# A decoder step with a mixture of experts: expert rows are added into a DRAM table of tokens instead of being stored by slot and gathered

**Profiler page.** How to read it: one execution, slowest core, us unless ns; L and a number is a source line. 1 busy time by engine, 2 the same in 40 slices (tenths; PEclk the granted TensorE clock), 3 DMA queues, 4 the chain that set the end, 5 groups by cost and what they waited for, 6 DMA issues and landing times.

```text
span 875.1 us, 13573 instructions
## 1 busy us (share of the span) xinstructions
PE 713.0 (81%) x3990; PEld 624.9 (71%) x3991; DVE 467.6 (53%) x620; ACT 313.2 (36%) x536; POOL 154.9 (18%) x218
## 2 busy tenths in 40 slices
PE   3799999799999999669999923898999998998000
PEld 2699996699998998558888822777788877887000
DVE  4611142744745746654233267687866778753355
ACT  4421211331434223512212104466665567642111
POOL 2400000020020110100000003022232222211574
PEclk9999998789999998679999955899999999999555
DMA  7621034104134000262010108779988889932574
GB/s 240 119 63 44 25 105 120 44 6 121 49 108 134 24 24 1 73 226 89 25 48 24 48 2 289 239 251 379 356 285 264 290 283 364 339 140 96 198 263 144
DMA packets 77624, 129.95 MB, mean 149 GB/s; under 512 B 17827, under 2 KB 50867, under 8 KB 77573
## 3 DMA queue, kind: packets, MB, share of 16 engines
q1 hardware_dynamic: 67588, 93.25, 32.8%
q0 software_dynamic: 10000, 36.25, 11.5%
HBM read 99.37 MB, written 31.17 MB: 149 GB/s over the span
## 4 chain that ended last, share of the span: by engine, by line
PE 51%; issue 28%; DVE 6%; POOL 6%; DMA 4%; ACT 2%; POOLq 0%; DVEq 0%; ACTq 0%; SPq 0%
PE banks L930 43%; PE banks L1179 2%; DMA b_w_raw<-in_w_up_dram 2%; POOL b_crs L594 2%; PE banks L1136 1%; POOL b_last_flat L657 1%; PE banks L920 1%; DVE b_el L1634 1%; POOL b_rstd L553 1%; POOL b_pair_i L653 1%; POOL b_at_r L590 1%; PE banks L1127 1%; DMA b_mixedT<-xn_rows,b_tok_i 1%; DMA b_last_flat<-y_slots,b_pair_i 1%; DVE b_pTs L1249 1%
## 5 line engine op out<-in xcount | busy, mean ns | idle before, releaser
L930 PE MATMUL banks<-b_xTh,b_wl 128*128 128x344 f32 x432 | 142.4, 330 | 0.7 <-DVE b_xTl L1256 0.7
L930 PE MATMUL banks<-b_xTl,b_wh 128*128 128x344 f32 x432 | 139.9, 324 | 0.0
L930 PE MATMUL banks<-b_xTh,b_wh 128*128 128x344 f32 x432 | 139.7, 323 | 0.0
L930 PE MATMUL banks<-b_eh,b_xgl 128*128 (+1 forms) x208 | 86.2, 414 | 11.6 <-DVE b_el L1634 7.5
L930 PEld LDWEIGHTS banks<-b_xTh,b_wl 128*128 128x128 f32 x432 | 83.0, 192 | 4.3 <-issue 3.4
L930 PE MATMUL banks<-b_eh,b_xgh 128*128 (+1 forms) x208 | 83.3, 401 | 0.0
L930 PE MATMUL banks<-b_el,b_xgh 128*128 (+1 forms) x208 | 83.2, 400 | 0.0
L930 PEld LDWEIGHTS banks<-b_xTl,b_wh 128*128 128x128 f32 x432 | 83.0, 192 | 0.0
L930 PEld LDWEIGHTS banks<-b_xTh,b_wh 128*128 128x128 f32 x432 | 82.9, 192 | 0.0
L717 ACT COPY b_hcb<-banks 128x344 f32<-128x344 f32 x36 | 16.0, 445 | 147.3 <-PE banks L930 147.3
L930 PE MATMUL banks<-b_w_oh,b_mix_l 128*128 128x512 f32 x144 | 59.2, 411 | 5.0 <-DVE b_mix_l L1484 2.6
(11 more groups left out here) (289 smaller groups left out, 1392.3 us busy)
## 6 DMA issues: line engine op xcount, KB each, us to landing
b_w_raw<-in_w_gate_dram SPq DMA_DIRECT2D x32, 512.0 KB
y_slots<-b_mixedT POOLq DMA_DIRECT2D x25, 512.0 KB
y_slots<-b_v_tok SPq DMA_DIRECT2D x16, 512.0 KB, 5.5
b_w_raw<-in_w_up_dram SPq DMA_DIRECT2D x16, 512.0 KB
b_junk<-in_w_up_dram SPq DMA_DIRECT2D x16, 512.0 KB
b_gf<-in_w_down_dram SPq DMA_DIRECT2D x16, 512.0 KB, 6.3
b_mixedT<-in_w_down_dram SPq DMA_DIRECT2D x16, 512.0 KB, 7.8
b_w_raw<-in_w_in_dram SPq DMA_DIRECT2D x14, 512.0 KB
```

Source lines behind the costliest of these rows:

```text
L930: mm = pe.matmul(out, lhs[:, c, 0:n], rhs(c), start=c == 0 and x == 0, stop=c == chunks - 1 and x == 2)
```

**Old kernel.**

| | us |
|---|---|
| median of 3 runs | 878.38 (873.88 to 880.18) |
| span of the profiled execution (no other time of it is given) | 875.1 |
| its mean granted TensorE clock | 0.903 of full speed |
| projection, attention and convolution | 0 to 380 |
| output projection, norm, routing scores | 380 to 520 |
| placing, first gathers and weights | 520 to 571 |
| expert stage, first to last tile store | 571 to 809 |
| the end: gathers, sum, norm, stores | 809 to 875.1 |

**Task.**

```python
x = x + mixed @ w_out
xn2 = rmsnorm(x, norm2_g).reshape(n * t, D_MODEL)
x = x + hierarchical_moe(xn2, ...)        # each token: the 2 best of the 4 experts of its group
# inside: act = silu(xt @ w_gate[e]) * (xt @ w_up[e]) * gates[:, e];  out = sum over e of act @ w_down[e]
y = rmsnorm(x, final_g)
```

**Patch.** The DRAM tensor `y_slots` (4,096 rows) gives way to `acc_rows`: one row per token and 128 spare rows behind them (`NT` = 1,032 to `NT + P`). In the norm stage SP stores each residual tile `x2` into `acc_rows`, ahead of the store of its normed tile. In the expert stage POOL's `tile` copies the token numbers of tile u to `to_i[k]`, waits until the accumulate of tile u-1 has landed, and adds the 128 rows of `y_sb[k]` to the rows of their tokens by one indirect DMA with an add. Slots in use within one tile have different tokens, since a tile belongs to one expert; neighbouring tiles may share tokens, and the wait keeps them apart.

An unused slot now points to a spare row of its own, `NT + p`: the table product carries token number minus `NT` minus p (`tok_off`, one DVE operation more; `row_f` and `token_no` hold the parts), and `NT + p` is added when it is read out. `xn2_rows` gets 128 spare rows too. Two stores of zeros fill the spare rows in place of the 16.

At the end SP waits for all accumulates, loads the nine tiles of `acc_rows` to `acc` (which lies where the weights of the experts were), ACT, POOL and DVE norm them in place, and SP stores them. There are no gathers, no additions, and no buffers that are used twice.

```diff
-    xn2_d = nc.dram_tensor("xn2_rows", [NT, D], F32, kind="Internal").ap()
-    y_d = nc.dram_tensor("y_slots", [SLOT_TILES * P, D], F32, kind="Internal").ap()
+    xn2_d = nc.dram_tensor("xn2_rows", [NT + P, D], F32, kind="Internal").ap()
+    acc_d = nc.dram_tensor("acc_rows", [NT + P, D], F32, kind="Internal").ap()
...
-                for x in range(FILL // 4):
-                    sp.dma_start(y_d[ds((i * (FILL // 4) + (LEAST_TILES + x)) * P, P), :].rearrange("p (c f) -> p c f", c=KC), zeros).then_inc(y_filled, 16)
-            for x in range(FILL // 4):
-                at = (SLOT_TILES - FILL // 4 + x) * P
-                sp.dma_start(y_d[at:at + P, :].rearrange("p (c f) -> p c f", c=KC), zeros).then_inc(y_filled, 16)
+            for rows in (xn2_d, acc_d):
+                sp.dma_start(rows[NT:NT + P, :].rearrange("p (c f) -> p c f", c=KC), zeros).then_inc(spare_zeroed, 16)
...
             def store_xn2(t, k):
+                n = rows_of(t)
+                sp.wait_ge(x2_ready, t + 1)
+                rows = x2[0:n, t, :] if isinstance(t, int) else x2[:, ds(t, 1), :].rearrange("p o d -> p (o d)")
+                sp.dma_start(acc_d[cols(t), :], rows).then_inc(x2_stored, 16)
                 sp.wait_ge(xn2_ready, t + 1)
                 sp.dma_start(xn2_d[cols(t), :], xn2[k][0:rows_of(t), :]).then_inc(xn2_stored[k], 16)
...
+            for k in range(2):
+                stored = sp.value_load(plan[0:1, PL_STORED + k:PL_STORED + k + 1], min_val=8 * LEAST_TILES, max_val=8 * SLOT_TILES)
+                sp.wait_ge(y_stored[k], stored)
+                sp.sem_inc(sp_held, 1)
+            for t in range(ALLT):
+                sp.dma_start(acc[0:rows_of(t), t, :], acc_d[cols(t), :]).then_inc(acc_in[t], 16)
+            for t in range(ALLT):
+                dst = y_sample[:, 0, :] if t == TILES else y_prompt[0][cols(t), :]
                 sp.wait_ge(out_ready, t + 1)
-                sp.dma_start(dst, out_rows[k][0:n, :]).then_inc(out_stored[k], 16)
+                sp.dma_start(dst, acc[0:rows_of(t), t, :]).then_inc(out_stored, 16)
...
-            def tile(u, k):
+            def tile(u, k, before_it):
 
                 gather_x(u + 3, 1 - k)
+                pool.tensor_copy(to_i[k][:, :], slot_tok[:, col(u)]).then_inc(to_staged, 1)
+                if before_it is not None:
+                    pool.wait_ge(y_stored[1 - k], before_it)
+                    pool.sem_inc(pool_held, 1)
                 pool.wait_ge(y_left_ready, u + 1)
                 pool.wait_ge(y_right_ready, u + 1)
+                pool.wait_ge(to_staged, u + 1)
                 pool.sem_inc(pool_held, 1)
-                pool.dma_start(y_d[cols(u), :], y_sb[k]).then_inc(y_stored[k], 16)
+                pool.indirect_dma_start(acc_d, at_row(to_i[k][:, :]), y_sb[k], None, compute_op=ALU.add).then_inc(y_stored[k], 16)
...
-            for k in range(LB):
-                gather_pair(k, k, P)
-            with pool.Fori(0, ALLT // LB - 2) as i:
-                for k in range(LB):
-                    rstd3(i * LB + k)
-                    gather_pair(i * LB + (k + LB), k, P)
...
+            with pool.Fori(0, TILES) as t:
+                rsqrt(2, t, ms3_ready, eps3_added, rstd3_ready, P)
+            rsqrt(2, TILES, ms3_ready, eps3_added, rstd3_ready, NS)
...
+            for t in range(ALLT):
                 n = rows_of(t)
-                act.wait_ge(x3_ready, t + 1)
-                squares(2, t, x2[0:n, t, :] if isinstance(t, int) else x2[:, ds(t, 1), :].rearrange("p o d -> p (o d)"), junk, ms3_ready, n)
+                act.wait_ge(acc_in[t], 16)
+                squares(2, t, acc[0:n, t, :], junk, ms3_ready, n)
...
+            dve.tensor_tensor(tok_off[:, :, :], token_no[:, :].unsqueeze(1).broadcast_to([P, 2, ALLT]), row_f[:, :, :],
+                              ALU.subtract).then_inc(tok_off_ready, 1)
...
-            dve.tensor_copy(slot_tok[:, 0:PLANNED], bank[:, 2, 0:PLANNED]).then_inc(slots_ready, 1)
+            dve.tensor_scalar(slot_tok[:, 0:PLANNED], bank[:, 2, 0:PLANNED], iota_p[:, 0:1], None, ALU.add).then_inc(slots_ready, 1)
...
+            for t in range(ALLT):
                 n = rows_of(t)
                 dve.wait_ge(rstd3_ready, t + 1)
+                dve.scalar_tensor_tensor(out=acc[0:n, t, :], in0=acc[0:n, t, :], scalar=rstd[2][0:n, col(t)], in1=gf[0:n, :],
                                          op0=ALU.mult, op1=ALU.mult).then_inc(out_ready, 1)
```

More of the change, by code:

```diff
@@ L244, in hybrid_layer_step @@
         last = ExitStack()
-        last_flat = alloc(last, "last_flat", [P, 3 * LB * D])
+        acc = alloc(last, "acc", [P, ALLT, D])
         last.close()
@@ L288, in hybrid_layer_step @@
         tok_i = [alloc(second, f"tok_i{i}", [P, 1], I32) for i in range(2)]
-        pair_i = [[alloc(second, f"pair_i{i}_{j}", [P, 1], I32) for j in range(2)] for i in range(LB)]
+        to_i = [alloc(second, f"to_i{i}", [P, 1], I32) for i in range(2)]
         second.close()
@@ L313, in hybrid_layer_step @@
         spare = carve(D)
-        pair_rows = [[last_flat[:, (2 * i + j) * D:(2 * i + j + 1) * D] for j in range(2)] for i in range(LB)]
-        out_rows = [last_flat[:, (2 * LB + i) * D:(2 * LB + i + 1) * D] for i in range(LB)]
         const_made, const_in, late_const_in = sem("const_made"), sem("const_in"), sem("late_const_in")
@@ L582, in _ @@
             iota(iota_row[:, :], [[1, P]], 0, 0)
[L583 removed]
+            iota(iota_p[:, :], [[0, 1]], NT, 1)
             iota(steps128[:, :], [[P, ALLT]], 0, 0)
[L585 removed]
+            iota(token_no[:, :], [[P, ALLT]], -NT, 1)
             assert made.n == CONST_ALL, made.n
@@ L640, in _ @@
             tiles_used = pool.value_load(plan[0:1, PL_TILES:PL_TILES + 1], min_val=LEAST_TILES, max_val=SLOT_TILES)
-            with pool.Fori(0, LEAST_TILES // 2) as i:
+            pool.wait_ge(x2_stored, 16 * ALLT)
+            tile(0, 0, None)
+            tile(1, 1, 16)
+            with pool.Fori(1, LEAST_TILES // 2) as i:
                 for k in range(2):
-                    tile(i * 2 + k, k)
+                    tile(i * 2 + k, k, i * 16 + 16 * k)
             with pool.Fori(LEAST_TILES // 2, SLOT_TILES // 2) as i:
@@ L1738, in _ @@
                         dve.sem_inc(dve_held, 1)
-            def add_pair(t, k, arrived):
-                n = rows_of(t)
-                dve.wait_ge(pair_gathered[k], arrived)
-                st.then(dve.tensor_tensor(x2_of(t), x2_of(t), pair_rows[k][0][0:n, :], ALU.add))
-                dve.tensor_tensor(x2_of(t), x2_of(t), pair_rows[k][1][0:n, :], ALU.add).then_inc(x3_ready, 1)
-            def last_norm(t, k, free):
+            dve.wait_ge(gf_in, 16)
+            for t in range(ALLT):
                 n = rows_of(t)
                 dve.wait_ge(rstd3_ready, t + 1)
-                if late(t, LB):
-                    dve.wait_ge(out_stored[k], free)
-                dve.scalar_tensor_tensor(out=out_rows[k][0:n, :], in0=x2_of(t), scalar=rstd[2][0:n, col(t)], in1=gf[0:n, :],
+                dve.scalar_tensor_tensor(out=acc[0:n, t, :], in0=acc[0:n, t, :], scalar=rstd[2][0:n, col(t)], in1=gf[0:n, :],
                                          op0=ALU.mult, op1=ALU.mult).then_inc(out_ready, 1)
-            dve.wait_ge(gf_in, 16)
-            add_pair(0, 0, 32)
-            add_pair(1, 1, 32)
-            last_norm(0, 0, 0)
-            add_pair(2, 2, 32)
-            last_norm(1, 1, 0)
-            for i in range(1, ALLT // LB):
-                for k in range(LB):
-                    t = i * LB + k
-                    add_pair(t, k, i * 32 + 32)
-                    last_norm(t - 1, (t - 1) % LB, (t - 1) // LB * 16)
-            last_norm(ALLT - 1, LB - 1, (ALLT - 1) // LB * 16)
 CONST_ALL = 28
```

53 lines of the change are left out of this document (9 added, 44 removed).

**After the run.** The kernel now needs 2.6% less time.

| | before | changed |
|---|---|---|
| time, median | 879.28 us (4 runs, 873.88 to 880.25) | 857.68 us (4 runs, 849.32 to 858.12) |
| ratio | | 0.974 [0.969, 0.979] |
| span of the profiled execution | 875.1 | 856.0 (its time: 857.81) |
| start to the first tile's write | 570.83 | 575.51 |
| expert stage, first write to last | 237.84 | 248.42 |

The kernel is 2.6% faster. Of the 19.1 us that the span lost, the end gave 34.4, the expert stage took 10.6 back, and 4.7 more had gone before it began. The table's three parts of before follow from the earlier trace rows; two more profiles of before have an end of 67.9 and 68.0 us and a stage of 238.6 and 237.1, so the end may have given 1.5 us more than this pair of profiles shows. The windows of the changed kernel, in the columns of the earlier trace rows: the stage, the end, and a tile of the stage with little traffic.

The account below looks back on a forecast made before the run. POOL's gathers were taken to bound the end, and only what reaches PE to count in the expert stage. 875.1 - 33.6 + 9.4 + 0.2 = 851.1 us of span, 3.3 more for the median: 854, range 845 to 869.

Parts of the forecast that it names:

- The end: After the last expert tile's write: gathers and additions vanish, loads, norm and stores remain; 66.4 to 32.8 us, -33.6.
- the slow roots of before: End: if every POOL root cost what the slow ones do, 2.5 us per tile, the gain is 7 us less.
- a rival: End bound by POOL's roots, 861 us; against it, only one DVE operation per tile left beside them; within the forecast's spread.
- The expert stage: Accumulates replace 25 stores and read 0.52 MB more each; +9.4 us, bounds 0 and 19.
- 7 saturated tiles: Expert stage: seven windows with a DMA share of 0.95 or more, where 1.35 us of extra reading cannot hide; 9.4 us.
- The new wait: Expert stage, POOL: accumulate u waits for u-1 to land, 8.8 us against an interval of 9.9; priced at 0.
- the mark that I had set: Expert stage: POOL before the accumulate must wait for DVE's half tile; if for the accumulate's landing, the chain rules.
- The cover of 2.4 us for the gather: Expert stage: slack of the gather behind the accumulate before PE turns its rows; holds only if accumulates do not slip.
- The turning point: Expert stage: from an accumulate landing time L of 11.3 us on, the kernel is slower than before.
- The rival's line: Chain of accumulates sets the pace: stage grows 24 x (L - 9.9), L the landing; chance 0.20 above 11.3, 0.13 for 10.4 to 11.3.
- Intervals: Expert stage, between accumulates: 9.4 to 9.5 us in ordinary tiles, 13 to 14 in saturated ones.
- Everything else: Before the expert stage: zero stores gone and nine residual stores added, nothing; one DVE operation before the one-hot table, +0.2 us.

Follow-up runs that it names:

- the run with grouped roots: Changed kernel with POOL's roots at the end taken for 1, 2, 3, 2 and 1 token tiles at a time: 849.82 us, ratio 0.967 to before.
- before with the wait: Kernel before, with POOL waiting for the store of tile u-1 ahead of the store of tile u, plain stores: 877.12 us, ratio 1.001.
- the changed order: Gather queued behind the accumulate's wait, as in the changed kernel: five profiles (changed twice, zero stores kept twice, grouped roots), stage 247.0 to 250.5 us.
- The run with the gather in front: Changed kernel with POOL issuing the gather of tile u+4 before the accumulate of tile u: 854.92 us, ratio 0.971 to before.
- one experiment on it: Changed kernel with each tile added into two tables, both accumulates waited for before the next pair: 911.1 us, ratio 1.038 to before.
- two runs with them: Changed kernel with all 16 zero stores put back, into an unused tensor, profiled twice: spans 853.1 and 859.3 us; median 854.84 us.

**Why the prediction was right, and where it was not.**

- **The total.** 854 forecast, 857.7 measured, inside 845 to 869. The steps add up to nearly the right sum, with errors in the parts that evened out and one term that no step held. A part of the nearness is luck: 3.3 us were added to the span for the median, the difference between before's median and one profiled span, while the changed kernel's execution of 857.81 us has a span of 856.0, 1.8 apart. The sum fell 4.9 us short in the span, and this took 1.5 of them back.
- **The end: -33.6 forecast, -34.4 measured.** The mechanism was right: with no gathers, POOL's queue stops being the pace. Against before's other two profiles, with ends of 67.9 and 68.0, the end gave 35.8 or 35.9. One step inside was off. The loads were issued 6.85 us after the last accumulate started, not 5.7 (+1.2): the landing of an accumulate was put as a store's and one pass more, and it is more than that: 4.1 us without the addition, 2.7 more with it. And the end was to be bound both by bytes and by POOL at 1.7 us a turn. Both came: the DMA share is 1.02 at 402 GB/s from 834 to 852 us, and the turn is 1.73. But the turn has another reason than the sum of POOL's steps: each root is held until DVE's 1.28 us scaling is done. That the two limits meet is what the run with grouped roots shows, which has fewer turns and the same end. The prediction took the slow roots of before for 7 us that might be lost; that DVE stands beside them it weighed only in a rival. The page "SBUF — State Buffer" of the Trainium skill, under who interferes with whom, says that a DVE instruction with two SBUF inputs and a GpSimd one that reads SBUF exclude each other for the whole instruction; DVE's scaling has two such inputs, and POOL's 0.57 us alone and 1.24 beside it agree.
- **The expert stage: +9.4 forecast, +10.6 measured, for reasons only half right.** The one term, 7 saturated tiles at 1.35 us, is by the runs three: up to 2 us for the scatter itself (240.1, within 0.4 of before with the wait), 4 for the reading of the destination (244.0 and 244.2), 4 for the wait (247.0 to 250.5 with it). The reading costs the DMA engines more than I priced, 1.74 us, but reaches PE as less: 4 us in 25 tiles, and not 9.4 in seven. And a third of the growth had no term of its own: PE's own busy time rose by 3.6 us (231.9 against 228.3), with a second fall of the granted clock in the stage. That number repeats (231.5 to 232.1 in three more profiles of the changed order, 229.5 in the fourth).
- **The new wait, priced at 0: this step failed.** The landing I chose, 8.8, is the measured median to the tenth; that is luck, for the four other profiles of the changed order have 7.9, 8.0, 8.1 and 9.0. But I compared a median with a mean interval of 9.9; already before, the shortest interval was 8.9. Each interval has to hold its own landing; landings spread from 6.1 to 11.3 and intervals from 7.6 to 13.3, the longer ones partly made by the wait. So 13 of 25 waited (10, 10, 11 and 15 in the other four), and the mark that I had set ("POOL must wait for DVE, not for a DMA") came out half on the wrong side. The cover of 2.4 us for the gather was computed with an accumulate that does not slip; it slips, and PE waited for gathers three times, 4.0 us. The prediction named the condition and gave it no price between 0 and 24 x (L - 9.9). The run with the gather in front shows it: the waits grow and their cost goes.
- **The turning point.** The rival's line, stage growth = 24 x (L - 9.9), was not reached, but one experiment on it holds: with start and median landing at 12.8 us it gives 70, the stage grew by 66.6, and the kernel became 3.8% slower. Where between 8.8 and 12.8 the sign turns no run shows.
- **Intervals.** Forecast 9.4 to 9.5 in ordinary tiles and 13 to 14 in saturated ones. The changed kernel's lie from 7.6 to 13.3, 13 of 24 between 9.4 and 11: the cost is spread, which belongs to the failed split above.
- **Everything else: 0.2 forecast, 4.7 seen before the stage.** The zero stores were rightly put at nothing, as far as two runs with them can tell. For the rest the repeats leave 0 to some 4 us: before's own stage started anywhere from 567.9 to 574.6, and the mean difference is 3.6. The sum had no term for it, and this is what lies between its 851.1 us of span and the 856.0 measured (4.5 beyond its 0.2, and 1.2 in the stage, less 0.8 at the end).

**What to carry to other kernels.**

When a new wait goes onto a queue, compare its slowest landing, not its median, with the shortest interval (7.8 us against 8.9 cost nothing that shows, 11.3 against 8.9 cost 4 us of stage); and look first at what is queued behind it, for moving that ahead of the wait removed the wait's cost while the waits stayed. Price an accumulate by an overwrite of the same rows and by the accumulate, since the reading of the destination stands in no byte count, only in the DMA share. Ask of a share whether it is an average over stretches with different limits: 0.79 for the whole end was 1.02 where the work was. Before two parts of a profile are put down to an edit, look at the same part in a second execution.

**What the runs showed of the hardware that I had not expected.**

- An indirect accumulate of 128 rows of 4 KB takes 1.6 us on POOL and lands in 6.1/8.8/11.3 us; the same scatter without addition takes 0.99 and lands in 3.3/5.1/8.6. All 16 engines are busy 1.74 us longer for each, and the reading is absent from the GB/s (113 at a share of 0.49 against 105 at 0.27).
- The same accumulate instruction lasts 1.6 us on POOL at the median and up to 2.66 at single places (2.26 at 644.13). No run here took that apart.
- A POOL operation on 128x1 that takes 0.19 or 0.57 us alone lasts 1.23 or 1.24 beside a DVE scaling of 1.28. Which of the two steps is caught makes a turn 1.73 or 2.17 us and the end 32.1 or 34.9; at 1.73 the DMA engines are full beside it (1.02), at 2.17 they are not (0.71).
- One program's stretch up to the first expert tile varied by 3.8 us between three executions, and the place where the granted clock fell to 0.50 moved from about 325 to about 345 us between them.
